# The first expert's token rows fetched by an indirect DMA instead of gathered by selection matmuls

**Trace summary.** How to read it: one execution, slowest core, us unless ns; L and a number is a source line. 1 busy time by engine, 2 the same in 40 slices (tenths; PEclk the granted TensorE clock), 3 DMA queues, 4 the chain that set the end, 5 groups by cost and what they waited for, 6 DMA issues and landing times.

```text
span 1495.8 us, 19373 instructions
## 1 busy us (share of the span) xinstructions
PE 1469.2 (98%) x6720; PEld 1210.4 (81%) x6720; DVE 1211.9 (81%) x968; ACT 1010.5 (68%) x831; POOL 179.9 (12%) x180
## 2 busy tenths in 40 slices
PE   8999999999999999999999999999999999999996
PEld 6887888888887778888888888888888888888885
DVE  5898645547898688888888888888888888888886
ACT  5775543444786477777777777777777777777774
POOL 2790000000790100000000000000000000000000
PEclk9999999999999899999999999999999999999999
DMA  9645555546555589999999999999999999999993
GB/s 350 203 169 169 203 191 184 195 153 227 180 187 169 183 319 378 389 360 391 372 354 394 379 359 392 387 361 376 390 371 365 393 382 357 387 385 351 386 368 135
DMA packets 192444, 457.95 MB, mean 306 GB/s; under 512 B 7473, under 2 KB 9569, under 8 KB 192402
## 3 DMA queue, kind: packets, MB, share of 16 engines
q1 hardware_dynamic: 188594, 444.63, 81.9%
q0 software_dynamic: 3808, 12.77, 3.0%
HBM read 449.50 MB, written 7.86 MB: 306 GB/s over the span
## 4 chain that ended last, share of the span: by engine, by line
PE 91%; DVE 4%; ACT 3%; issue 1%; DVEq 0%; DMA 0%; ACTq 0%
PE ps L1328 29%; PE ps L1330 29%; PE ps L1329 29%; PE ps L1540 2%; ACT w_hi L521 2%; DVE w_lo L822 2%; PE ps L1408 1%; PE ps L1633 0%; ACT b_tok L760 0%; PE ps L1417 0%; DVE actT_lo L886 0%; PE ps L1371 0%; DVE h L850 0%; PE ps L1623 0%; ACT actT_hi L537 0%
## 5 line engine op out<-in xcount | busy, mean ns | idle before, releaser
L822 DVE TENSOR_TENSOR w_lo<-raw,w_hi 128x2048 fp32r<-128x2048 f32 x418 | 959.3, 2306 | 226.7 <-ACT w_hi L521 224.4
L521 ACT ACTIVATE w_hi<-raw 128x2048 fp32r<-128x2048 f32 x420 | 804.2, 1917 | 255.0 <-PE ps L1330 255.0
L1328 PE MATMUL ps<-w_hi,actT_hi 128*128 128x512 f32 (+1 forms) x1440 | 566.9, 394 | 6.2 <-DVE actT_lo L886 2.6
L1330 PE MATMUL ps<-w_hi,actT_lo 128*128 128x512 f32 (+1 forms) x1440 | 558.4, 388 | 0.0
L1329 PE MATMUL ps<-w_lo,actT_hi 128*128 128x512 f32 (+1 forms) x1440 | 557.9, 387 | 0.0
L1328 PEld LDWEIGHTS ps<-w_hi,actT_hi 128*128 128x128 f32 x1440 | 270.9, 188 | 64.1 <-DVE w_lo L822 4.9
L1330 PEld LDWEIGHTS ps<-w_hi,actT_lo 128*128 128x128 f32 x1440 | 270.8, 188 | 56.3
L1329 PEld LDWEIGHTS ps<-w_lo,actT_hi 128*128 128x128 f32 x1440 | 271.2, 188 | 52.4
L1328 PE MATMUL ps<-w_hi,branch_hi 128*128 128x512 f32 x600 | 236.2, 394 | 0.6 <-DVE branch_lo L1038 0.6
L1330 PE MATMUL ps<-w_hi,branch_lo 128*128 128x512 f32 x600 | 234.1, 390 | 0.0
L1329 PE MATMUL ps<-w_lo,branch_hi 128*128 128x512 f32 x600 | 233.8, 390 | 0.0
(11 more groups left out here) (178 smaller groups left out, 495.3 us busy)
## 6 DMA issues: line engine op xcount, KB each, us to landing
raw<-in_l_moe_w SPq DMA_DIRECT2D x336, 1024.0 KB, 7.2
raw<-in_l_w_in SPq DMA_DIRECT2D x35, 1024.0 KB, 5.2
raw<-in_l_ffn_w SPq DMA_DIRECT2D x33, 1024.0 KB, 5.1
raw<-in_l_w_o SPq DMA_DIRECT2D x8, 1024.0 KB, 4.9
raw<-in_l_w_b SPq DMA_DIRECT2D x4, 1024.0 KB, 4.8
raw<-in_l_w_a SPq DMA_DIRECT2D x4, 1024.0 KB, 4.9
gain<-in_l_norm POOLq DMA_DIRECT2D x3, 512.0 KB, 4.4
sum_rows<-x POOLq DMA_DIRECT2D x3, 512.0 KB, 6.1
```

The source lines that it names most:

```text
L521: nc.scalar.activation(w_hi[u.split][:, :], raw[u.raw][:, :], ACT.Copy).then_inc(unit_hi, 1)
L822: nc.vector.tensor_tensor(w_lo[u.split][:, :], raw[u.raw][:, :], w_hi[u.split][:, :], ALU.subtract).then_inc(unit_lo, 1)
L1328: mm(dst, act_hi, wh, start=start, stop=False)
L1330: return mm(dst, act_lo, wh, start=False, stop=stop)
```

**Timings so far.**

| What | Value |
|---|---|
| Median of 3 runs | 1497.08 us (1496.94 to 1497.76) |
| The profiled execution's own time | 1497.49 us |
| Its span in the profile | 1495.8 us, clock 0.993 |
| PE (TensorE matmul) busy | 1469.2 us, 98% |
| DVE (VectorE) busy | 1211.9 us, 81% |
| ACT (ScalarE) busy | 1010.5 us, 68% |
| POOL (GpSimd) busy | 179.9 us, 12% |
| Chain that ended last | PE 91%, DVE 4%, ACT 3% |

**Computes.**

```python
def swiglu(h, w1, w3, w2):
    return (jax.nn.silu(h @ w1) * (h @ w3)) @ w2

def moe_ffn(h, router, we1, we3, we2):
    logits = (h @ router).astype(jnp.float32)
    top_vals, top_idx = lax.top_k(logits, TOP_K)          # 2 of 8
    top_w = jax.nn.softmax(top_vals, axis=-1)
    combine = jnp.sum(jax.nn.one_hot(top_idx, N_EXPERTS) * top_w[..., None], axis=-2)
    out = jnp.zeros_like(h)
    for e in range(N_EXPERTS):
        out = out + combine[..., e:e + 1] * swiglu(h, we1[e], we3[e], we2[e])
    return out

for layer in range(2):
    x = x + token_mixer(rmsnorm(x, norm1[layer]), ...)
    h = rmsnorm(x, norm2[layer])
    x = x + (moe_ffn(h, ...) if layer % 2 else swiglu(h, ...))
return rmsnorm(x, final_norm)
```

**Modification.** The first expert's rows are fetched by the same indirect DMA, issued once h is stored and `slots(0)` is done, and transposed by `gather_rows(0)`. TensorE's `slots(0)` comes ahead of it, and VectorE's `slots(0)`, one unit's low part and `overflow` come ahead of the low part of the transposed rows. `sel` is still made; `gather` stays for experts with more than 128 tokens.

```diff
--- before.py
+++ after.py
@@ -497,11 +497,14 @@
                 eng.dma_start(h_rows[P * t:P * t + P, :], h[:, t, :]).then_inc(h_stored, 16)
             eng.dma_start(h_rows[SEQ:SEQ + P, :], h[:, 0, :]).then_inc(h_stored, 16)
             eng.wait_ge(h_stored, 16 * (TT + 1))
+            eng.wait_ge(slots_ready, 1)
+            eng.indirect_dma_start(hsel_tok, None, h_rows[:, :],
+                                   bass.IndirectOffsetOnAxis(ap=slot_row[:, 0:1].bitcast(mybir.dt.uint32), axis=0)
+                                   ).then_inc(hsel_landed, 16)
 
             for i in range(E - 1):
                 eng.wait_ge(slots_ready, i + 2)
-                if i:
-                    eng.wait_ge(gather_done, 2 * (i + 1))
+                eng.wait_ge(gather_done, 2 * (i + 1))
                 eng.indirect_dma_start(hsel_tok, None, h_rows[:, :],
                                        bass.IndirectOffsetOnAxis(ap=slot_row[:, i + 1:i + 2].bitcast(mybir.dt.uint32), axis=0)
                                        ).then_inc(hsel_landed, 16)
@@ -1234,14 +1237,14 @@
 
             def start(i, prepared):
                 select(i, i if isinstance(i, int) else None, 0 if isinstance(i, int) else 1)
+                if isinstance(i, int):
+                    slots(i)
+                    lo(Unit(MOE0 + 1))
+                    overflow()
                 gathered_lo(i, (0,))
-                if isinstance(i, int):
-                    lo(Unit(MOE0 + 1))
                 gathered_lo(i, (1,))
                 if isinstance(i, int):
                     lo(Unit(MOE0 + 2))
-                    slots(i)
-                    overflow()
                 first_g(i, up(i, 0, prepared))
 
             def first_g(i, n):
@@ -1615,8 +1618,6 @@
             def gather(i, b):
 
                 if b == 0:
-                    if isinstance(i, int) and i == 0:
-                        eng.wait_ge(h_scaled, TT)
                     eng.wait_ge(sel_ready, i * TT + TT)
                 for k in range(4 * b, 4 * b + 4):
                     for t in range(TT):
@@ -1627,7 +1628,7 @@
             def gather_rows(i):
 
 
-                eng.wait_ge(hsel_landed, i * 16)
+                eng.wait_ge(hsel_landed, i * 16 + 16)
                 for b in range(2):
                     for k in range(4 * b, 4 * b + 4):
                         last = nc.tensor.transpose(ps[:, 2 + b, P * (k % 4):P * (k % 4) + P],
@@ -1688,10 +1689,12 @@
                         last.then_inc(scatter_done, 1)
 
             def start(i, prepared):
-                gather(i, 0)
-                gather(i, 1)
                 if isinstance(i, int):
                     slots(i)
+                    gather_rows(i)
+                else:
+                    gather(i, 0)
+                    gather(i, 1)
                 up_w1(i, 0)
                 if isinstance(i, int):
                     eng.wait_ge(items_ready, 1)
```

**Estimate beforehand.** TensorE was taken as the bound. First product 6.3 us later, plus 0.8 for the clock, less 1.2 for the item list, made 5.9 us, hence 1503 us; predicted 1503.2 us, range 1501 to 1506.

**Outcome.** The kernel now needs 0.59% more time.

The changed kernel takes 1506.11 us, the median of 5 runs (1505.54 to 1506.31); the kernel before takes 1497.38 us on the same chip. The ratio is 1.0059, 95% interval 1.0048 to 1.007: slower by 8.7 us, where 5.9 had been forecast. The profiled execution took 1506.11 us and its span is 1504.5 us, 8.7 above the span before.

The account below looks back on a forecast made before the run.

Parts of the forecast that it names:

- the direction: Whole kernel: slower by over 0.2%, chance 0.92; within 0.2%, 0.06; faster by over 0.2%, 0.02.
- The chain that was forecast: Start of the expert stage: h stored, fetch issued and landed, four transposes, split, first product at about 529 us.
- The issue of the fetch: GpSimd, after h's last store lands, 4.1 us from its issue at 515.60: can issue at about 519.9 us.
- The first product: TensorE, first expert: comes at about 529 us, 6.3 us later than before.
- the claim that the weight stream pauses during the fetch: DMA engines during the first expert's fetch: weight stream pauses, from a DMA share of 0.04 at 520 to 522 us.
- the landing in 6.5 to 7 us: First expert's fetch, issue to landing: estimated 6.5 to 7 us, landing near 526.7; seven later fetches took 8.8 to 9.3.
- the clock, put at 0.8 us: TensorE's first products: it idles instead of gathering and starts them partly at the half clock, costing 0.8 us.
- The four transposes: TensorE, after the fetch lands: four passes at the gather's 0.17 us each, 0.7 us.
- What came back: w3 products' wait for the item list until 529.63: list now made during the fetch, 1.2 us back.
- the split, shorter than put: Split of the transposed bank, between the transposes and the first product: estimated at 1.5 us.
- A landing of 9.1 us: Slower case for the first expert's fetch: landing takes 9.1 us, and the kernel takes 1505.5 us.
- The way in which it could have ended not slower: Fetch over idle queues lands in about 3 us: first product shifts 2.5, 1.2 come back, 1498.8 us, within 0.2%.

**Why the direction was right and the size too small.**

**The main cause.** TensorE waits 8.85 us for a fetch that cannot be issued before h has been stored and the row numbers are made, and it starts again at half clock. With the fetch still issued but the rows taken from the old gather passes, the kernel took 1497.69 us against 1496.69 before, ratio 1.0008 (0.9998 to 1.0017), where the change has 1.0059: all but about 1 us of the loss (2.5 at the upper end of the interval) is this wait and what follows it. The 32 gather passes that were removed had taken 5.45 us, but they could start as soon as the selection matrix was there, and needed neither the store nor the row numbers.

**The chain that was forecast** (store of h, fetch, four transposes, split, first product) is the chain that the trace shows, and the direction held. The issue of the fetch was put at about 519.9 us and came at 520.12, in part by luck: the rows it was read from, the last store issued at 515.60 and landed 4.1 us later, add up to 519.7, and in the changed kernel's profile that store was issued 0.60 us earlier, took 4.5 us to land, and about 0.6 us more passed before GpSimd issued the fetch. The first product was put 6.3 us later than before, and came 7.68 later.

**The step that failed first: the claim that the weight stream pauses during the fetch, and the landing in 6.5 to 7 us drawn from it.** The fetch took 7.7 us. The stream resumed, and the change itself had let it: it moves VectorE's subtraction that makes the low part of the second weight unit ahead of the split of the fetched rows. The subtraction's end at 521.46 us frees a weight buffer, and a 1 MB load is issued at 521.49 us, 1.4 us behind the fetch. The trace before shows the same dependence, its subtraction ending at 524.27 us and its load starting at 524.30:

```profile
521.99 2.28 DVE L822 TENSOR_TENSOR w_lo<-raw,w_hi 128x2048 fp32r<-128x2048 f32 x1
...
524.30 25.04 SPq L368 DMA_DIRECT2D raw<-in_l_moe_w  x9
```

So the quiet window that the claim rested on, 520 to 522 us, did not show a pause until a landing near 526.7. With the subtraction put back behind the split of the first bank the fetch landed in 4.2 us and the kernel took 1502.5 us, ratio 1.0037 (1.0023 to 1.0051). With the same subtraction made again but no buffer freed, it landed in 5.5 us and the kernel took 1503.39, ratio 1.0046 (1.0029 to 1.0063). So the load cost the fetch about 2.2 us, by one landing each, and the estimate of 6.5 to 7 for quiet queues was too long by at least 1: two errors in opposite directions, of which the load's was larger, and that the estimate came within about 1 us of the 7.7 is luck. The Trainium skill, "DMA: Bandwidth & Descriptors", section "Issuing engines are not separate DMA queues", says that transfers started by different engines run on the same 16 DMA engines and interleave. The trace agrees: 0.5 MB of rows and 1 MB of weights share them from 522 to 528 us.

**The second miss, and the larger: the clock, put at 0.8 us, cost 2.1.** TensorE's granted clock was 0.50 from before the wait until past 534 us, that is 1.2 of 2.4 GHz. It had been 0.50 at 508 to 520 us before the change too, and rose to 0.88 at 520 to 522 us while the gather passes ran; without them TensorE did next to nothing there, and the clock stayed. The first eleven products took 4.74 us (530.38 to 535.12) where the same eleven had taken 2.64 before (522.70 to 525.34). The four transposes ahead of them took about 1.15 us (527.85 to the start of the split at 529.00), put at 0.7. With TensorE kept busy during the wait by matmuls nobody reads, the kernel took 1503.5 us, ratio 1.0042 (1.0025 to 1.0059); in its profile, of an execution of 1504.9 us, the eight transposes took 1.09 instead of 1.97 us, but TensorE waited 0.90 us ahead of them and 0.97 us behind them, and the first products ran at half clock again. With the subtraction put back as well it took 1500.51 us, ratio 1.0025 (1.0015 to 1.0035); in its profile the clock was full from 524 us on and the eleven products took 2.66 us, so there the clock's cost was gone.

**What came back** was sized well: TensorE's wait for the list of experts with more than 128 tokens, 1.18 us before, is gone, against a forecast of 1.2.

The terms as measured: 7.68 for the first product, 2.10 for the clock, less 1.18 for the item list, make 8.60 us; the first expert's next transposes are 8.62 us later. The forecast had 6.3 + 0.8 - 1.2 = 5.9. Of the 2.7 us that it lacked, the half clock has about 1.7 (1.3 in the products, 0.4 in the transposes) and the later landing about 1.2; the split, shorter than put, and rounding take 0.2 back. A landing of 9.1 us had been put at 1505.5 us; the fetch landed in 7.7 and the kernel still took 1506.11 (0.3 us of this is the kernel before, 1497.38 and not 1497.08). So the landing alone does not account for the miss, and the clock is the term that was most mis-sized. The way in which it could have ended not slower, a fetch that lands in about 3 us, did not come about: even with no load and no long subtraction beside it, it took 4.2. Its time of 1498.8 us does not follow from the terms named for it either: 1497.08 + 2.5 - 1.2 is 1498.4.

**What to carry to other kernels.**

A fetch that hides behind other work in steady state stands bare in the first round: price it there from its first dependence (here the store) to its first use, and add what the clock loses when the passes during which it had risen are gone. When a change moves an instruction ahead, ask which buffer its end frees and which transfer that starts; here a load of 1 MB ran into the very fetch that TensorE was waiting for. Passes that look wasteful on the busiest engine can be the shortest way when nothing else has to be waited for.

**What the runs showed of the hardware that was not expected.**

GpSimd's issue of the first expert's indirect fetch took 1.06 us in the two kernels in which VectorE ran only short instructions beside it, and 2.21 to 2.28 in the four, the changed kernel among them, in which VectorE was in a 128x2048 subtraction. In the changed kernel the issue ends 0.94 us after the subtraction (522.40 against 521.46), in the run that made it without freeing the buffer 0.93 after (522.00 against 521.07), as if GpSimd had begun its work only then; that is inferred from these ends. The Trainium skill, "SBUF — State Buffer", section "Who interferes with whom", says that a VectorE instruction with two SBUF inputs contends with a GpSimd instruction that reads SBUF. The trace agrees in so far as the subtraction has two such inputs, raw and w_hi, the row numbers that the fetch reads lie in SBUF, and the issue is longer beside it; that this port is the cause no run here shows.

What stays open: the fetch took 5.4 instead of 4.2 us with TensorE busy and neither load nor subtraction beside it, and 8.8 instead of 7.7 in the run that left its rows unused. So the shares of load and subtraction in a single landing are good to about a microsecond.
